# Shift row, rounded column sums and plain transposes at the sub-layer boundaries, with twelve unread products into each FFN

**Trace summary.** How to read it: one execution, slowest core, us unless ns; L and a number is a source line. 1 busy time by engine, 2 the same in 40 slices (tenths; PEclk the granted TensorE clock), 3 DMA queues, 4 the chain that set the end, 5 groups by cost and what they waited for, 6 DMA issues and landing times.

```text
span 1559.5 us, 24322 instructions
## 1 busy us (share of the span) xinstructions
PE 1529.1 (98%) x10060; PEld 1390.0 (89%) x10060; DVE 1109.6 (71%) x1311; ACT 761.6 (49%) x947; POOL 165.3 (11%) x96
## 2 busy tenths in 40 slices
PE   7999999999999999999999999999999999999998
PEld 5999879998988889999899998799989788899986
DVE  5887765867896977677666776577878978665453
ACT  3544454556473446444454443554746544554442
POOL 0000002303311110000000000040324011000000
PEclk9999999999999999999999999999999999999999
DMA  9998965656777856788757877375567777555662
GB/s 342 304 312 273 332 181 172 175 153 184 210 237 228 269 175 206 248 268 270 251 185 249 278 255 263 110 224 163 162 203 231 224 246 243 162 173 179 188 190 95
DMA packets 196978, 343.69 MB, mean 220 GB/s; under 512 B 15730, under 2 KB 107122, under 8 KB 196868
## 3 DMA queue, kind: packets, MB, share of 16 engines
q1 hardware_dynamic: 178724, 276.07, 56.3%
q10 hardware_dynamic: 18144, 66.07, 12.9%
HBM read 341.05 MB, written 1.05 MB: 219 GB/s over the span
## 4 chain that ended last, share of the span: by engine, by line
PE 86%; DVE 9%; issue 2%; ACT 2%; DMA 1%; SPq 0%; POOL 0%; DVEq 0%; ACTq 0%; POOLq 0%
PE ps L686 11%; PE ps L689 11%; PE ps L688 10%; PE ps L703 6%; PE ps L702 6%; PE ps L704 6%; PE ps L1015 6%; PE ps L1017 6%; PE ps L1016 6%; PE ps L1077 4%; PE ps L1079 4%; PE ps L1078 4%; DVE w_lo L1412 3%; DVE ada_acc L1428 2%; PE ps L741 1%
## 5 line engine op out<-in xcount | busy, mean ns | idle before, releaser
L1412 DVE TENSOR_TENSOR w_lo<-w_raw,w_hi 128x1024 fp32r<-128x1024 f32 x480 | 614.0, 1298 | 165.2 <-ACT w_hi L1137 164.7
L1137 ACT ACTIVATE w_hi<-w_raw 128x1024 fp32r<-128x1024 f32 x490 | 506.4, 1052 | 345.1 <-DMA w_raw<-in_w_ffn_out 113.8
L686 PE MATMUL ps<-h_hi,w_hi 128*128 128x256 f32 x1408 | 400.3, 285 | 3.5 <-DVE w_lo L1412 2.8
L689 PE MATMUL ps<-h_hi,w_lo 128*128 128x256 f32 x1408 | 398.0, 284 | 0.0
L688 PE MATMUL ps<-h_lo,w_hi 128*128 128x256 f32 x1376 | 390.1, 283 | 0.0
L686 PEld LDWEIGHTS ps<-h_hi,w_hi 128*128 128x128 f32 x1408 | 271.0, 192 | 5.8 <-DVE w_lo L1412 4.0
L689 PEld LDWEIGHTS ps<-h_hi,w_lo 128*128 128x128 f32 x1408 | 271.0, 192 | 0.0
L688 PEld LDWEIGHTS ps<-h_lo,w_hi 128*128 128x128 f32 x1376 | 264.8, 192 | 1.0 <-issue 1.0
L1077 PE MATMUL ps<-h_hi,w_hi 128*128 128x256 f32 x704 | 201.6, 286 | 0.0
L1079 PE MATMUL ps<-h_hi,w_lo 128*128 128x256 f32 x704 | 199.2, 283 | 0.0
L1078 PE MATMUL ps<-h_lo,w_hi 128*128 128x256 f32 x704 | 199.2, 283 | 0.0
(11 more groups left out here) (280 smaller groups left out, 1871.8 us busy)
## 6 DMA issues: line engine op xcount, KB each, us to landing
w_raw<-in_w_ffn_in SPq DMA_DIRECT2D x176, 512.0 KB, 4.6
w_raw<-in_w_in SPq DMA_DIRECT2D x168, 512.0 KB, 3.7
ada_slab<-in_w_ada ACTq DMA_DIRECT2D x126, 512.0 KB, 4.6
w_raw<-in_w_ffn_out SPq DMA_DIRECT2D x88, 512.0 KB, 3.8
ada_slab_first<-in_w_ada SPq DMA_DIRECT2D x16, 512.0 KB, 9.7
w_raw<-in_w_ssm_out SPq DMA_DIRECT2D x16, 512.0 KB, 4.1
w_raw<-in_w_out SPq DMA_DIRECT2D x16, 512.0 KB, 3.6
w_raw<-in_w_pool_out SPq DMA_DIRECT2D x8, 512.0 KB, 3.7
```

The costliest lines, as they stand in the source:

```text
L686: mm(out, wh[:, cs], HH[:, k, :], start=(k == 0 and t == 0), stop=False)
L689: ins = mm(out, wl[:, cs], HH[:, k, :], start=False, stop=(c != 0 and k == KD - 1 and t == 1))
L1137: fn(WH[:, n % N_HI, 0:width], RAW[:, n % N_RAW, 0:width], ACT.Copy).then_inc(w_hi, 1)
L1412: dve.tensor_tensor(WL[:, n % N_RAW, 0:width], RAW[:, n % N_RAW, 0:width], WH[:, n % N_HI, 0:width], ALU.subtract).then_inc(w_lo, 1)
```

**Starting point.**

- median of 3 runs: 1562.97 us (1561.45 to 1563.51)
- the profiled execution's own time: 1561.29 us
- its span: 1559.5 us
- PE, PEld busy: 98%, 89%
- DVE, ACT, POOL busy: 71%, 49%, 11%
- DMA: 343.69 MB, mean 220 GB/s
- chain that ended last: PE 86%, DVE 9%, issue 2%, ACT 2%, DMA 1%
- granted TensorE clock over the span: 0.997

**Reference program.**

```python
def modulate(h, shift, scale):
    return h * (1 + scale[:, None, :]) + shift[:, None, :]

def reference(x, c, ...):                     # x is 256 x 1024, float32, 2 layers
    for i in range(DEPTH):
        mod = jax.nn.silu(c) @ w_ada[i] + b_ada[i]
        sh1, sc1, g1, sh2, sc2, g2, sh3, sc3, g3 = jnp.split(mod, 9, axis=-1)
        h = modulate(rms_norm(x, norm_pre[i, 0]), sh1, sc1)
        x = x + 0.5 * g1[:, None, :] * rms_norm(swiglu_ffn(h, ...), norm_post[i, 0])
        h = modulate(rms_norm(x, norm_pre[i, 1]), sh2, sc2)
        x = x + g2[:, None, :] * rms_norm(hybrid_mixer(h, ...), norm_post[i, 1])
        h = modulate(rms_norm(x, norm_pre[i, 2]), sh3, sc3)
        x = x + 0.5 * g3[:, None, :] * rms_norm(swiglu_ffn(h, ...), norm_post[i, 2])
    return x
```

**Modification.** The shift becomes a row too: it is summed over the partitions once, in the middle of the sub-layer ahead (after chunk 50 of an FFN, at chunk 100 of a mixer), and VectorE adds it when it scales the tile with rstd (`h_full`), half a tile at a time. The turn is then a plain transpose. Scale, shift and gate sums go through rounded products: `ada_acc` is split into a high part (ScalarE) and a low part (VectorE), at set chunks of each sub-layer. The last three chunks of an output are multiplied one half at a time, with a signal behind each half; ScalarE's squares are written to SBUF instead of PSUM. Into a mixer the first turn stands ahead of the last three products of the sub-layer before, and gate sums and second turn behind all the first tile's products. Into an FFN, between the gate sums and the second turn, TensorE makes twelve rounded 512-column products into banks 2 and 3, which nobody reads and the turn overwrites. In the mixer, the first Newton step of the SSD norm signals that PSUM has been read, and TensorE waits for that signal instead of the finished rstd; one group of products moves from chunk 71 to 72.

```diff
+        ACCH = {n: at(f"ada_acc_hi{n}", [P, D], F32R, scr_off + i * D * 4) for n, i in ((1, 0), (0, 1), (2, 1))}
+        SHROW = at("shift_row", [P, D], F32, scr_off + 2 * D * 4)
...
+                    for k in range(n - TAIL, n - LAST):
                         if tt == 0:
                             before(k)
                         wh, wl = weights(BASE[s] + c0 + k)
-                        ins = rows_out(wh, wl, hi, lo, k, tt, False, k == n - 1)
+                        for half in range(2):
+                            ins = half_out(wh, wl, hi, lo, k, tt, half, False, False)
                         if tt:
                             ins.then_inc(w_used, 1)
-                    if tt == 0:
-                        ins.then_inc(y0_ps.sem, 1)
-
-            def shifts(b, tt):
-
-                if tt == 0:
-                    pe.wait_ge(ada_used.sem, ada_used.at(b, 16))
-                else:
-                    pe.wait_ge(ysq_ok.sem, ysq_ok.at(b - 1, 4))
-                for k in range(KD):
-                    mm(PS[:, 2 * tt + k // 4, (k % 4) * P:(k % 4 + 1) * P], part(0)[:, k * P:(k + 1) * P], ones,
-                             start=(k % 4 == 0), stop=False)
+                    for half in range(2):
+                        for k in range(n - LAST, n):
+                            if tt and half and k == n - 1 and s + 1 < SUBS and (s + 1) % 3 == 1:
+
+                                h_turn(s + 1, 0)
+                            if tt == 0 and half == 0:
+                                before(k)
+                            wh, wl = weights(BASE[s] + c0 + k)
+                            ins = half_out(wh, wl, hi, lo, k, tt, half, False, k == n - 1)
+                            if tt and half:
+                                ins.then_inc(w_used, 1)
...
 
             def h_turn(b, tt):
 
-                pe.wait_ge(f_ok.sem, f_ok.at(b, tt + 1))
                 for half in range(2):
-                    for k in range(4 * half, 4 * half + 4):
-                        ins = mm(PS[:, 2 * tt + half, (k % 4) * P:(k % 4 + 1) * P], Y[:, tt, k * P:(k + 1) * P], DG[:, tt, :],
-                                 start=False, stop=(k % 4 == 3))
+                    pe.wait_ge(f_ok.sem, scaled(b, 2 * tt + half + 1))
+                    for k in range(4):
+                        ins = pe.transpose(PS[:, 2 * tt + half, k * P:(k + 1) * P],
+                                           Y[:, tt, half * HALF + k * P:half * HALF + (k + 1) * P], ident)
                     ins.then_inc(t_ps.sem, 1)
 
-            def scale_sums(t, bank):
-
-                pe.wait_ge(ada_used.sem, ada_used.at(t, 8))
+            def column_sums(n, t, bank):
+
+                pe.wait_ge(acc_hi, acc_parts(n, t))
+                pe.wait_ge(acc_lo, acc_parts(n, t))
+                rounded = ONER[:, 0:1].to_broadcast([P, P])
                 for half in range(2):
                     cs = slice(half * HALF, (half + 1) * HALF)
-                    ins = mm(PS[:, bank + half, :], ones, part(1)[:, cs], start=True, stop=True)
-                ins.then_inc(a_ps.sem, 1)
+                    mm(PS[:, bank + half, :], rounded, ACCH[n][:, cs], start=True, stop=False)
+                    ins = mm(PS[:, bank + half, :], rounded, ACCL[:, n * D + half * HALF:n * D + (half + 1) * HALF],
+                             start=False, stop=True)
+                return ins
+
+            def scale_sums(t, bank):
+
+                column_sums(1, t, bank).then_inc(a_ps.sem, 1)
+
+            def shift_sums(t, bank):
+
+                column_sums(0, t, bank).then_inc(sh_ps.sem, 1)
 
...
             def gate_sums(t):
 
-                pe.wait_ge(ada_used.sem, ada_used.at(t, 24))
-                for half in range(2):
-                    cs = slice(half * HALF, (half + 1) * HALF)
-                    ins = mm(PS[:, 4 + half, :], ones, part(2)[:, cs], start=True, stop=True)
-                ins.then_inc(g_ps.sem, 1)
+                column_sums(2, t, 4).then_inc(g_ps.sem, 1)
 
             def gate_row_sums(b):
 
                 pe.wait_ge(yg_ok.sem, yg_ok.at(b - 1, 2))
-                pe.wait_ge(xsq_ok.sem, xsq_ok.at(b, 2))
                 gate_sums(b)
 
             def ffn(s):
                 f = 2 * (s // 3) + (s % 3) // 2
                 if s:
-                    shifts(s, 0)
                     h_turn(s, 0)
-                    shifts(s, 1)
                     gate_row_sums(s)
+                    for i in range(12):
+
+                        mm(PS[:, 2 + i % 2, :], ONER[:, 0:1].to_broadcast([P, P]), ACCH[2][:, 0:HALF], start=True, stop=True)
                     h_turn(s, 1)
                 for c in range(N_IN):
                     if s == 0 and c == 3:
...
-                    pe.wait_ge(srstd_ok.sem, srstd_ok.at(layer, 1))
+                    pe.wait_ge(sstat_read.sem, sstat_read.at(layer, 1))
                     pe.wait_ge(fpn_ok.sem, fpn_ok.at(layer, 1))
...
-                shifts(s, 0)
-                h_turn(s, 0)
-                pe.wait_ge(yg_ok.sem, yg_ok.at(s - 1, 4))
-                pe.wait_ge(xsq_ok.sem, xsq_ok.at(s, 4))
+                pe.wait_ge(yg_ok.sem, yg_ok.at(s - 1, 3))
+                pe.wait_ge(ysq_ok.sem, ysq_ok.at(s - 1, 3))
                 for j in range(4):
-                    if j == 2:
-                        gate_row_sums(s)
-                        shifts(s, 1)
-                        h_turn(s, 1)
                     if j % 2 == 0:
                         pe.wait_ge(hl_ok.sem, hl_ok.at(s, j // 2 + 1))
                     token_chunk(BASE[s] + j, j, 6, HH, HL, KD, (0,), range(2))
-                pe.wait_ge(hl_ok.sem, hl_ok.at(s, 4))
+                gate_row_sums(s)
+                h_turn(s, 1)
+                pe.wait_ge(yg_ok.sem, yg_ok.at(s - 1, 4))
                 for j in range(4):
+                    if j % 2 == 0:
+                        pe.wait_ge(hl_ok.sem, hl_ok.at(s, 3 + j // 2))
                     token_chunk(BASE[s] + j, j, 6, HH, HL, KD, (1,), range(2)).then_inc(w_used, 1)
...
-                fn(RT[:, tt:tt + 1], SY[:, 2 * tt + 1:2 * tt + 2], ACT.Sqrt, scale=1.0 / D, bias=SV[:, tt:tt + 1])\
-                    .then_inc(yrt_ok.sem, 1)
+
+            def y_square_half(b, tt, half):
+
+                s, n = b - 1, 2 * tt + half
+                half_of_y(s, n)
+                fn(JUNK[:], PS[:, 4 + n, :], ACT.Square, accum_out=SY[:, n:n + 1]).then_inc(ysq_ok.sem, 1)
+                act.wait_ge(ysq_ok.sem, ysq_ok.at(s, n + 1))
+                if half == 0:
+                    fn(SV[:, tt:tt + 1], SY[:, n:n + 1], ACT.Identity, scale=1.0 / D, bias=EPS[:]).then_inc(part_ok.sem, 1)
+                else:
+                    act.wait_ge(part_ok.sem, parts(s + 1, 0, tt))
+                    fn(RT[:, tt:tt + 1], SY[:, n:n + 1], ACT.Sqrt, scale=1.0 / D, bias=SV[:, tt:tt + 1]).then_inc(yrt_ok.sem, 1)
+
+            def y_square(b, tt):
+                y_square_half(b, tt, 0)
+                y_square_half(b, tt, 1)
 
...
+                    fn(JUNK[:] if b else PS[:, half, :], X[:, tt, cs], ACT.Square, accum_out=SX[:, n:n + 1])\
                         .then_inc(xsq_ok.sem, 1)
...
                 split_to(ts + N_HI + 1)
+                if (s + 1) % 3 == 1:
+                    y_square_half(s + 1, 1, 0)
+                    split_to(ts + N_HI + 2)
+                    h_hi(s + 1, 0)
+                    y_square_half(s + 1, 1, 1)
+                    x_square(s + 1, 1)
+                    split_to(ts + N_HI + 3)
+                    h_hi(s + 1, 1)
+                    return
                 y_square(s + 1, 1)
                 h_hi(s + 1, 0)
                 x_square(s + 1, 1)
                 split_to(ts + N_HI + 2)
                 h_hi(s + 1, 1)
+
+            def acc_hi_part(n, t):
+                act.wait_ge(ada_used.sem, ada_used.at(t, 8 * (PARTS.index(n) + 1)))
+                if n == 2 and t:
+                    act.wait_ge(sh_ps.sem, sh_ps.at(t - 1, 1))
+                if n == 0:
+                    act.wait_ge(g_ps.sem, g_ps.at(t - 1, 1))
+                fn(ACCH[n][:], part(n), ACT.Copy).then_inc(acc_hi, 1)
+
+            def shift_row(t, bank):
+                act.wait_ge(sh_ps.sem, sh_ps.at(t - 1, 1))
+                fn(SHROW[:].rearrange("p (b n) -> p b n", b=2), PS[:, bank:bank + 2, :], ACT.Copy).then_inc(sh_ok.sem, 1)
...
+            def y_gate_half(b, tt, half):
+
+                s, n = b - 1, 2 * tt + half
+                if n == 0:
+                    dve.wait_ge(g_ok.sem, g_ok.at(s, 1))
+                dve.wait_ge(ysq_ok.sem, ysq_ok.at(s, n + 1))
+                cs = slice(half * HALF, (half + 1) * HALF)
+                dve.tensor_tensor(Y[:, tt, cs], PS[:, 4 + n, :], GROW[:, cs], ALU.mult).then_inc(yg_ok.sem, 1)
+
...
+            def h_full(b, tt):
+
+                if tt == 0:
+                    dve.wait_ge(sh_ok.sem, sh_ok.at(b - 1, 1))
+                for half in range(2):
+                    cs = slice(half * HALF, (half + 1) * HALF)
```

(207 more changed lines are left out.)

15 lines of the change are left out of this document (5 added, 10 removed).

**Estimate beforehand.** TensorE (98% busy) was taken to bound the kernel, waiting for the normalisation chain or turning and shifting alone at five boundaries. Terms: 14 + 4 + 1 + 3 - 1 = 21 us less, 1542 us, range 1535 to 1551.

**Outcome.** The edit hardly moved the run time (-0.34%).

The changed kernel takes 1556.96 us (median of 6 runs, 1554.82 to 1557.32) against 1562.59 us before on the same chip: a ratio of 0.9966, 95% interval 0.9956 to 0.9976. It is faster, by 5.6 us, where 21 were forecast. The profiled span went from 1559.5 to 1553.9 us.

What follows compares the result with a forecast made beforehand.

Steps and rivals of the forecast that it cites:

- Mixer boundaries: Into each of two mixers: shifts removed, turns halved, gate sums cheaper, leaving 6 of some 13 us; saves 7 us, twice: 14.
- its loss to the lower clock (1.7 us): First twelve products into the mixer take 4.42 us against a pitch of 0.23 us, about 1.7 us lost to lower clock.
- Boundaries into an FFN: At three boundaries: shorter chain and half-tile turns let products start earlier, about 1.4 us each, three times 4 us together.
- The unread products: Twelve products into an FFN, 2.7 us inside the wait, ending about 2 us before it does; cost nothing, shorten idle stretch.
- The mixer's middle: TensorE's wait for rstd_ssm, 3.9 us, mostly goes: 3 us saved.
- The end of the kernel: At the kernel's end, 1 us saved.
- Sums that should cancel: Scale sums get cheaper by what the shift sums cost.
- The clock, forecast within 1 us: A clock dip behind remaining waits, together with more splitting on VectorE and ScalarE, costs 1 us.
- The way to end slower: Waits lower the clock at all five boundaries, 4 us each, and splits starve weight chunks in every sub-layer: 1567 us.

**Why the prediction was right in direction and wrong in size.**

**The main cause.** The kernel became 5.6 us faster where 21 were forecast, and 11.4 of the missing 15 us have one cause. The change put a new 32-byte tensor ahead of the area of SBUF that holds the activations and the mixer's tiles, and so moved that area by 64 bytes. The 512-column products with such a tile as the stationary operand (the one that is loaded into the array first) went from 0.2267 to 0.2333 us each. For 1,728 of them that is 11.4 us, which took back most of what the change gained elsewhere. The shift of 64 bytes alone, put into the kernel before, cost 11.95 us (1573.1 against 1561.1 us); the changed kernel with its addresses put back as they were had the short pitch again and took 1549.1 us instead of 1557.0. The prediction summed engines, waits and clock, and had no term for where the tiles lie: this step was missing, though the line that moves them was in the change. The Trainium skill, page "SBUF — State Buffer", section "Operand start alignment", asks that an operand start at a multiple of its element size, and says itself that this is about legality and not speed; all addresses here keep that rule, and the products still differ by 3%.

**Mixer boundaries, forecast 7 us each.** Right in mechanism: shifts gone, turns halved, sums cheaper, the first tile's products no longer waiting for all squares. They gained 6.3 and 4.7 us. The step that missed was to take the first boundary for both: its loss to the lower clock (1.7 us) was counted twice, while in the same profile the second had the same 2.28 us wait and no such loss. What was left beside the products was also 6.8 us and not 6.

**Boundaries into an FFN, forecast 1.4 us each.** They gained 1.0 us each (9.2 to 8.15 us): the second turn began 6.80 us behind the output instead of 7.34, and the FFN's products 1.35 us behind it instead of 1.85. That the first half comes from the half tile squared and gated early, and the second from the turn by halves, was not tested. The forecast read the time up to the second turn as a wait. In the kernel before TensorE had no idle time there, as shifts and gate sums filled it to within 0.1 us, and the clock fell behind none of these boundaries; taking that work out is what opened the wait. The unread products were forecast to cost nothing and to shorten the idle stretch: right. With these twelve products alone left out the wait grows from 2.05 to 4.84 us, the lower clock comes at all three boundaries, 6.8 us each time, and the ratio to the kernel before goes from 0.9966 to 0.9996, 4.7 us.

**The mixer's middle, forecast 3 us.** TensorE's waits of 3.9 us for the finished rstd of the SSD norm went, and 1.5 us for the low part of the forgetting attention's output as well; 0.4 us is new: 5.0 us. This term was sized too small. **The end of the kernel, forecast 1 us:** 0.5 us (from the last output product to the end 7.0 us before, 6.5 after).

**Sums that should cancel.** The forecast had the scale sums pay for the shift sums. Five shift sums of 0.93 us are new, and the scale sums got 0.8 us cheaper in each of three FFNs and 0.4 in each mixer: 1 to 1.5 us of cost stays, an estimate.

**The clock, forecast within 1 us.** In the changed kernel's profile the clock fell behind one boundary into an FFN, 1.4 us by the length of its stage (129.13 against 127.72 us). With the addresses put back it fell behind all three and at one mixer, some 5 us. That fits with 1549.1 us in place of the 1545.5 that the pitch alone gives, but no run shows it by itself. The idle stretch was nearly the same each time, 2.05 and 2.2 us at the longest, so the twelve products leave the outcome open and do not settle it. The Trainium skill, page "TensorE: Matmul & The Clock Gate", section "Part 1: The HAM clock gate", says that the window over which the chip looks at activity runs free and does not start with the kernel, so that the moment of a change varies; the trace agrees in so far as equal waits of one program had a fall behind them in one place and none in another.

Together, by the profiles: 10.9 + 3.1 + 5.0 + 0.5 = 19.5 us gained, 1 + 1.4 + 11.4 = 13.8 lost, 5.7 net; the spans differ by 5.6. The terms are read one by one and good to about 1 us: each profile also has a stretch at the lower clock in the first stage (from 45.6 and 45.9 us on), which no term counts. The way to end slower (the clock falls at every boundary, chunks starved) came in part: the clock fell at one boundary of five in this profile, at four of five with the addresses put back, but no wait on the split weights grew (2.8 us before and after).

**What to carry to other kernels.**

A new small tensor ahead of a large area moves everything behind it: where a kernel streams full-width products, compare the pitch of lines that the change does not touch before and after, and keep large operands at the addresses that were measured fast. Work that is taken off an engine may have filled a wait: ask what the engine then waits for, and what its clock does. Work that nobody reads can pay when it fills a wait of the array, but how much of the wait it must fill is to be read from the granted clock of several places and runs, not of one. A loss at the lower clock seen at one boundary is not to be multiplied by the number of boundaries.

**What the runs showed of the hardware that was not expected.**

The pitch of rounded 128x512 products depends on where the area of the stationary tiles starts: 0.2267 us at the old start and 256 bytes above it, 0.2333 at 64 bytes and 0.2325 at 128 bytes above it, all read from stretches at the full clock. The weight loads themselves show nothing (median 188 ns each time); it is visible in the products' length, 389 ns at the fast starts against 398 and 393 at 64 and 128 bytes. Whether the address counts or its distance to the streamed weights is open: at the fast starts the two lie a multiple of 256 bytes apart.

The unchanged kernel, too, comes with and without the low stretches: its runs at a mean granted clock of 1.000 took 1558.9 to 1559.4 us, those at 0.996 or 0.997 took 1561.0 to 1563.3. A difference of 2 us between two kernels can thus come from where the clock happens to fall, and the mean granted clock of each run tells.
